# Key scores of the second half kept in SBUF, with 12 instead of 16 late buffers for gathered expert rows

### What does this kernel compute?

```python
def peer_ffn(x, w_q, keys_1, keys_2, u_tab, v_tab):
    q = (x @ w_q).reshape(B, S, PEER_HEADS, PEER_KEY_DIM)
    s1 = jnp.einsum('bshd,nd->bshn', q[..., :PEER_HALF], keys_1)     # 128 key scores
    s2 = jnp.einsum('bshd,nd->bshn', q[..., PEER_HALF:], keys_2)     # 128 more
    v1, i1 = lax.top_k(s1, 16)
    v2, i2 = lax.top_k(s2, 16)
    cand_s = v1[..., :, None] + v2[..., None, :]                     # 256 sums
    cand_i = i1[..., :, None] * 128 + i2[..., None, :]
    top_s, pos = lax.top_k(cand_s, 16)
    idx = take_along_axis(cand_i, pos)
    gate = softmax(top_s)
    # per token: ue = u_tab[idx], ve = v_tab[idx]
    # y = sum over heads and the 16 of gelu(ue . x) * gate * ve
```

### What does the change do?

From the second half on, the key scores of each head have an SBUF buffer of their own (8 buffers of 4 KB a partition) in the memory of four ring slots of 8 KB. ScalarE writes all four tiles' scores there, and VectorE reads them from there in every unit. The stores and loads of the second half are dropped; those of the first half stay. The late ring has 12 slots. ScalarE waits ahead of the first of these buffers for the mixer's last use of that memory.

```diff
-EXTRA = 5
+EXTRA = 1
...
-    wide = [A_LATE, A_LATE + slot, A_BIAS, A_BIAS + slot, A_PAR + C_SINK]
+    wide = [A_PAR + C_SINK]
...
+    m.late_scores = [at(f"late_scores{h}", [P, GT, 2 * NKEYS], (A_LATE if h < GT else A_BIAS) + h % GT * D) for h in range(PH)]
...
-                        store_scores(head)
+                        if head < PH:
+                            store_scores(head)
...
-                    if i + LEAD < UNITS and not direct(i + LEAD):
+                    if i + LEAD < GT * PH and not direct(i + LEAD):
                         load_scores(i + LEAD)
...
                 act.wait_ge(match_done, head + 1)
-                if head > 0:
+                if 0 < head < PH:
                     act.wait_ge(scores_stored, 16 * head)
-                    act.wait_ge(scores_free, head if head <= PH else GT * PH + head - PH)
-                act.activation(key_scores, match, ACT.Copy).then_inc(match_taken, 1)
+                    act.wait_ge(scores_free, head)
+                if head == PH:
+                    act.wait_ge(late_x2_stored, 16 * GT)
+                    act.wait_ge(late_h2_ready, GT)
+                act.activation(key_scores if head < PH else mem.late_scores[head - PH], match, ACT.Copy).then_inc(match_taken, 1)
...
-                if direct(i):
+                if i >= GT * PH:
+                    dve.wait_ge(match_taken, head_of(i) + 1)
+                    sets = [mem.late_scores[i % PH][:, i // PH % GT, c * NKEYS:(c + 1) * NKEYS] for c in range(2)]
+                elif direct(i):
                     dve.wait_ge(match_taken, head_of(i) + 1)
```

More of the change, by code:

```diff
@@ L330, in build @@
         gates_out = nc.dram_tensor("late_gates", (2 * KO, P, GROUP), F32, kind="Internal").ap()
-        scores_out = nc.dram_tensor("key_scores", (2 * PH, GT, P, 2 * NKEYS), F32, kind="Internal").ap()
+        scores_out = nc.dram_tensor("key_scores", (PH, GT, P, 2 * NKEYS), F32, kind="Internal").ap()
         x, x2, guv, gates = mem.x, mem.x2, mem.guv, mem.gates
```

### Where does the old version spend its time?

One profiled execution on the slowest core, in us unless ns is written; L12 is line 12 of the kernel. 1 busy time (PEld: TensorE's weight loads), 2 busy tenths in 40 slices (PEclk: granted clock), 3 DMA queues, 4 the chain that ended last, 5 costly groups with the idle time before them and its releaser, 6 DMA issues.

```text
span 3195.0 us, 24496 instructions
## 1 busy us (share of the span) xinstructions
PE 2825.6 (88%) x7566; PEld 1354.2 (42%) x7566; DVE 2289.3 (72%) x5635; ACT 587.4 (18%) x1125; POOL 1326.1 (42%) x1074
## 2 busy tenths in 40 slices
PE   8999899989999999899898999987777777777777
PEld 6777444434444444344343444433223232233222
DVE  1455476677688888887776777777777777777775
ACT  3321211131132233111112111111111111111110
POOL 3324143343344444433443434444444444444442
PEclk9999899999999999999999999999999999999999
DMA  4214599999999999999999999999999999999995
GB/s 148 80 61 145 217 421 421 394 419 411 399 386 419 420 412 418 419 414 396 418 381 422 404 422 421 421 421 420 421 420 421 421 421 420 421 421 421 421 419 242
DMA packets 196116, 1197.97 MB, mean 375 GB/s; under 512 B 20872, under 2 KB 36496, under 8 KB 62736
## 3 DMA queue, kind: packets, MB, share of 16 engines
q0 software_dynamic: 147456, 1073.81, 81.2%
q1 hardware_dynamic: 48528, 122.59, 10.3%
HBM read 1172.19 MB, written 24.13 MB: 374 GB/s over the span
## 4 chain that ended last, share of the span: by engine, by line
PE 51%; DMA 33%; DVE 11%; issue 3%; ACT 1%; POOL 0%; SPq 0%; DVEq 0%; ACTq 0%; POOLq 0%
DMA row<-in_experts,index 32%; PE banks L1195 27%; PE banks L865 6%; PE banks L1097 5%; DVE row L1799 3%; PE banks L922 2%; PE banks L923 2%; PE banks L924 2%; PE banks L1109 2%; PE banks L1119 2%; DVE diag L1680 1%; PE banks L1092 1%; DMA late_gates<-late_gates 1%; PE banks L878 1%; DVE ind L1512 1%
## 5 line engine op out<-in xcount | busy, mean ns | idle before, releaser
L1195 PE MATMUL banks<-row,diag 128*128 128x512 f32 x4096 | 1896.0, 616 | 334.2 <-DVE diag L1680 334.0
L816 POOL DMA_INDIRECT row<-in_experts,index x1024 | 1213.8, 1185 | 1612.0 <-PE banks L1195 1487.2
L1799 DVE CUSTOM_DVE_ANT_0 row<-row,hcur 128x1024 f32<-128x1024 f32 x1024 | 1234.1, 1224 | 569.6 <-DMA row<-in_experts,index 543.0
L1195 PEld LDWEIGHTS banks<-row,diag 128*128 128x128 f32 x4096 | 780.8, 196 | 1409.0 <-issue 870.0
L1420 ACT ACTIVATE gelu<-dots 128x2 f32<-128x2 f32 x512 | 104.2, 204 | 2127.5 <-DVE dots L1799 2127.4
L1680 DVE TENSOR_SCALAR diag<-params,gelu,gate 128x128 f32<-128x128 f32 x1024 | 307.4, 344 | 2.0 <-ACT gelu L1420 1.8
L865 PE MATMUL banks<-h2T,wq 128*128 128x512 f32 x512 | 224.1, 596 | 1.1 <-ACT h2T L1256 1.1
L797 POOL TENSOR_TENSOR w_low<-stage,w_high 128x1024 fp32r<-128x1024 f32 x46 | 112.1, 2437 | 210.5 <-ACT w_high L1249 210.5
L1097 PE MATMUL banks<-late_hT,late_stage 128*128 128x512 f32 x400 | 175.9, 593 | 0.3 <-ACT late_hT L1395 0.3
L865 PEld LDWEIGHTS banks<-h2T,wq 128*128 128x128 f32 x512 | 97.9, 192 | 123.9 <-issue 122.4
L1420 ACT ACT_TABLE_LOAD x101 | 129.6, 1283 | 1.8
(11 more groups left out here) (233 smaller groups left out, 1902.0 us busy)
## 6 DMA issues: line engine op xcount, KB each, us to landing
stage<-in_weights SPq DMA_DIRECT2D x38, 512.0 KB, 3.5
late_stage<-in_weights SPq DMA_DIRECT2D x38, 512.0 KB, 7.8
wq<-in_w_query SPq DMA_DIRECT2D x16, 1024.0 KB, 16.7
row<-in_experts,index POOLq DMA_INDIRECT x1024, 23.1
key_scores<-scores_out SPq DMA_DIRECT2D x16, 384.0 KB, 12.3
scores<-key_scores SPq DMA_DIRECT2D x48, 128.0 KB, 7.1
stage<-in_w_out SPq DMA_DIRECT2D x8, 512.0 KB, 3.7
xt<-merged_branches SPq DMA_DIRECT2D x8, 512.0 KB, 13.5
```

What stands on the lines that cost most here:

```text
L816: pool.indirect_dma_start(out=rows[s], out_offset=None, in_=experts_in, in_offset=bass.IndirectOffsetOnAxis(ap=mem.index[:, i % INDEXES, k ...
L1195: last = pe.matmul(y[i // PH % 2][:, c, :], mem.diag[:, n % DIAGS, :], rows[SLOT_OF[n]][:, D + c * GROUP:D + (c + 1) * GROUP], start=False ...
L1799: last = dve.tensor_tensor_reduce(out=u, in0=u, in1=hcur[:, t % 2, :], scale=1.0, scalar=0.0, op0=ALU.mult, op1=ALU.add, accum_out=mem.dot ...
```

### How fast was the old version?

| | |
|---|---|
| median of 3 runs | 3201.84 us (3201.29 to 3204.54) |
| profiled execution | 3196.8 us, span 3195.0 us |
| PE busy | 2825.6 us (88%), granted clock 0.976 |
| DVE busy | 2289.3 us (72%) |
| POOL busy | 1326.1 us (42%) |
| ACT busy | 587.4 us (18%) |
| moved by DMA | 1197.97 MB, mean 375 GB/s |
| chain that ended last | PE 51%, DMA 33%, DVE 11% |

### What did the forecast say?

The DMA engines were taken to bound the second half, PE the query units once their stores went. Removed bytes 15 us less 5 us of idleness gave 10 us or a little more: 3191 us, likeliest between 3181 and 3202.

### What happened to the run time?

The edit hardly moved the run time (-0.47%).

The changed kernel takes 3185.44 us, the median of 5 runs (3181.93 to 3189.59), against 3201.4 us for the kernel before (3200.27 to 3204.54 in 5 runs). The ratio is 0.9953, 95% interval 0.9942 to 0.9964: 15 to 16 us less. The profiled execution took 3184.24 us, span 3182.4 us.

What follows compares the result with a forecast made beforehand.

Steps and rivals of the forecast that it cites:

- The limit: Second half: the DMA engines set the pace, 421 GB/s in a steady stretch with PE busy only 151.38 of 200 us.
- the mis-sized term: Second half: 8 stores and 24 loads removed, 6.3 MB, priced at 421 GB/s as about 15 us.
- The 5 us of DMA idleness that were to come back in the query units: Eight query units: without stores PE at 42.99 us a unit limits, DMA needs 42.4; about 5 us of idleness return.
- the stores' 7.5 us: Eight query units: the 8 removed stores of 384 KB, priced by bytes at 421 GB/s, 7.5 us.
- The ring: Second half, 12 slots instead of 16: dips expected, few that PE or the end feels; 12 should do in steady stretch.
- the strongest way to the other side: With 12 slots each query unit loses 4.1 us, together 33; removed 15 pay half, about 3220 us; slower had chance 0.14.

### Why was the prediction right in direction and too small in size?

**Cause.** The kernel took 3185.44 us instead of 3201.4, ratio 0.9953 (0.9942 to 0.9964), against 3191 us predicted with a range of 3181 to 3202. The main cause is that the 16 DMA engines set the pace of the second half, and the change takes 8 stores and 24 loads, 6.29 MB in packets of 1 KB, off them. With the transfers left out and all 16 ring slots kept, the kernel took 3182.49 us against 3200.93 before, 18.4 us less (13 to 24 us by the interval of the ratio); its last 24 units then gather other expert rows, as many of them. The cut of the ring to 12 slots, made alone, took it to 3203.11 us, ratio 1.0009 (1.0000 to 1.0019), so 2 to 3 us are given back.

**The limit.** The prediction said that the DMA engines bound the second half, with 421 GB/s in the steady units (those behind the eight that compute queries) and PE a quarter idle. That was right: putting only the 24 loads back into the changed kernel cost 10.6 us by the ratios although nothing read what they brought, and putting only the 8 stores back cost 7.0 us, each known to about 5 us.

The Trainium skill's "DMA: Bandwidth & Descriptors", section "Issuing engines are not separate DMA queues", says that transfers from any issuing engine run on the same 16 DMA engines and interleave. The run with the loads back agrees: loads issued by SyncE lengthened by 10.6 us a kernel that waits for gathers issued by GpSimd. The Trainium skill's same page gives 425 GB/s for 16 MB loaded by one core (section "Measured (HBM→SBUF, 128 partitions, SWDGE, issued from GpSimd)"); the trace's steady 421 GB/s lies 1% below it.

**The size of the removed transfers: the mis-sized term.** The prediction took 6.3 MB at the gathers' 421 GB/s, 15 us. In the trace's packet records a gather's packet of 8 KB takes 315.6 ns, 39 ns a KB, and a score packet of 1 KB 46.7 ns. The 6144 small packets and their 512 semaphore packets of 9.2 ns make 18.2 us on 16 engines. The run without the transfers cannot tell 15 from 18 us, as its interval holds both. Two kernels that read the same bytes in different packets, from different tensors, can: with 12.58 MB of loads added from unit 38 on in 1 KB packets the kernel took 3218.82 us, with the same bytes in 8 KB packets 3211.81 us, 7.0 us less. The added packets themselves took 48.3 and 314.1 ns there, which makes 37.1 and 30.2 us on 16 engines, 6.9 us apart.

The Trainium skill's "DMA: Bandwidth & Descriptors", section "Why small descriptors are slow (HBM only)", says that each packet carries a fixed overhead of about 3 cycles on the engine's inner bus, and descriptor data beside it. The trace agrees in kind: 46.7 ns for 1 KB and 315.6 ns for 8 KB lie on a line with about 8 ns for each packet, and the 4-byte packets take 9.2 ns.

**The 5 us of DMA idleness that were to come back in the query units.** This step failed. The prediction had it that PE, with 42.99 us a unit, would become the limit there, so that of the stores' 7.5 us only 2.5 would be gained. By the prediction's own rows this sum did not close: the units took 44.3 us against 43.3 us of transfers with the store and 42.99 us of PE, so 1 us a unit was unexplained. PE did become the limit for a time: from 1902.49 to 1945.48 us of the changed trace it runs 42.99 us without a gap. Idleness came too: over the query units the DMA rate fell from 418 GB/s to 412, which is (418 - 412) / 421 x 360 = 5 us of less data. The eight query units became 4.4 us shorter, and the store packets alone had taken 9.0 us. But the rest was not lost.

Where it went is seen by marks. A mark is the moment at which VectorE splits the positions of a unit's best sums, two units ahead of that unit's rows; marks 31 to 39 span the query units, 39 to 63 the steady ones. In the kernel without transfers and with 16 slots, the query units gained 3.6 us and the steady units 12.9 us, of which the loads' packets explain 9.2. There the ring carried the rest: at mark 39, 611 gathers had landed instead of 609, two gathers or 5 us ahead, and the unit from mark 39 to 40 took 36.8 us instead of 41.5. So gathers had run ahead while PE was behind, and PE caught up in the steady units, where a quarter of its time is idle. In the changed kernel the steady units gained 10.9 us, and the unit from 39 to 40 took 39.0 us. But 609 gathers had landed at mark 39, as before, so no such stock shows there. What its packet records do show is less data moved ahead of the landings: at mark 63, 993 gathers had landed in both kernels, but the packets moved made up 1000.9 gathers before and 997.4 after. These 3.5 gathers are 8.7 us of transfers that had brought no further gather to its landing, so a lower mean DMA rate need not cost time. That this is what absorbed the 5 us in the changed kernel is argued, not shown.

**The ring.** The prediction held that 12 slots would cost next to nothing, and the strongest way to the other side was 33 us lost in the query units, a time of 3220 us. The 33 us did not come: with the ring cut alone, the query units took 350.7 us against 350.8. The cost was not quite nothing: 2 to 3 us with the cut alone, all behind mark 39, and 1 to 3.5 us between the changed kernel and the one without transfers that kept 16 slots. The intervals of both comparisons reach to nothing.

**The sum.** Predicted 15 - 5 - 0 = 10 us; by medians the runs make it 18 - 0 - 2 or 3 = 15 to 16 us. The first two errors point the same way, and the range held the time because its low end allowed for all of the bytes and 5 us more. The parts are less certain than this sum looks: by marks the loads and the stores put back one at a time cost 12.2 and 10.9 us, 23 us together, more than the 18.2 us of their packets, and no run shows why.

### What carries over to other kernels?

Where the DMA engines are busy all the time, any transfer costs time off the end, also one that nobody waits for; price it by the packet times of its own size in the trace (here 46.7 ns for 1 KB, against 39 for the same bytes in an 8 KB packet), not by the bulk rate. Buffers beyond what keeps the queue filled are cheap to give away: four of 16 slots cost 2 to 3 us here, and the 6.3 MB of traffic that they were traded for brought 18. When another engine is the limit for some units only, and has slack behind them, do not subtract its stretch from the gain; ask whether the work ahead of it can be kept until it catches up.

### What did the runs show of the hardware that was not expected?

Fewer gathers in flight hardly slow the gathers. In the steady units a gather took a median of 29.6 us from issue to landing with 16 slots and 18.8 us with 12, at 421 and 420 GB/s (417 with the ring cut alone): the difference is time in the queue. At mark 63, 11 gathers were issued and not landed with 16 slots, 7 with 12. The answers for the gathers' landing from 2150 to 3050 us (minimum, median, maximum), first the kernel before:

```profile
DMA to landing us min/median/max: 26.2/29.6/31.9
```

and the changed kernel:

```profile
DMA to landing us min/median/max: 15.0/18.8/22.8
```

A load with 1 KB packets is slow to land beside gathers of 8 KB packets: the added 1 MB loads took 26.4 us in small packets and 10.0 us in large ones, although the DMA engines' own time for all 12 was 37.1 and 30.2 us. They read different tensors, so the packet size is the likely cause and not the only difference.

The 12-slot kernels show dips of the DMA rate in the steady units that the 16-slot ones do not. In the kernel with only the ring cut, 374.92 MB were moved from 2150 to 3050 us, against 378.61 MB before. That is 3.7 MB, 8.8 us at 421 GB/s, but the units in that stretch (marks 40 to 62) together took 908.6 us instead of 906.9. The packet records show what was missing: at mark 63, 993 gathers had landed in both, but the packets moved made up 997.1 gathers with the shorter ring and 1000.9 before. So the missing data are parts of gathers that had not landed in either kernel, and both had the same 993 to work with. That some DMA engines run ahead of the slowest until the ring holds them would explain such parts; no record here tells the 16 engines apart, so this stays open.
